# Second norm of a two-block forward pass: where the token factor is applied to the up projection

## The edit

The up projection's input is now `xT` times the norm weights alone. Its high part (ScalarE) and low part (VectorE) are written for each tile as soon as the tile's residual is final, inside the loop of the output units; `normalise(1, ...)` and `norm_split(1)` are gone. The matmuls of the norm stand inside the first two up units: both `norm_sum` after half of unit 0, `norm_spread` after half of unit 1. ScalarE copies the spread factor into `Vt`. For each of the 44 up units VectorE multiplies the result in `gb` by `Vt` into `scaled[s]` in SBUF, ahead of its split; the taps read `scaled[s]`, ScalarE's first tap too. The first four up units of f=0 stand ahead of TensorE's loop. TensorE now waits for `up_scaled` of the unit four back; at the start of f=1 unit 0 also waits for `out_read` of the last down tile (before, only the second unit of a pair did, and the first waited for the one before the last).

```diff
@@ TensorE
-            pe.wait_ge(sq_added, KD - 2)
-            norm_sum(zs[:], True, False)
-            pe.wait_ge(xsq_ready, 2 * KD)
-            norm_sum(ca[:], False, True).then_inc(xsq_used, 1)
-            norm_spread(1)
+            def ups(f, i, opening):
+                for q in range(2):
+                    for s in range(2):
+                        if not opening:
+                            pe.wait_ge(up_scaled, 4 * i + (2 * f * FF_CUT[0] + 2 * q + s - 3))
+                            if f and s == 0:
+                                pe.wait_ge(out_read, R_UP[1])
+                        else:
+                            pe.wait_ge(out_read, R_D + 5 + 2 * q + s)
+                        first = opening and q == s == 0
+                        u = unit(N_UP[f] + 4 * i + 2 * q + s, N_UP[f] + 2 * q + s, 2 * q + s, 0, H_HI, H_LO, parts=4,
+                                 ready=(h_ready, KD) if first else None, high=(hn_hi, KD) if first else None)
+                        for m in range(4):
+                            next(u)
+                            if first and m == 1:
+                                pe.wait_ge(sq_added, KD - 2)
+                                norm_sum(zs[:], True, False)
+                                pe.wait_ge(xsq_ready, 2 * KD)
+                                norm_sum(ca[:], False, True).then_inc(xsq_used, 1)
+                            elif opening and (q, s, m) == (0, 1, 1):
+                                norm_spread(1)
+                        for _ in u:
+                            pass
...
-                        pe.wait_ge(out_read, 2 * i + (R_UP[f] + q - 1))
...
+                if f == 0:
+                    ups(0, 0, True)
+                with pe.Fori(1 - f, FF_CUT[f] // 2) as i:
+                    ups(f, i, False)
@@ ScalarE
                 sc.wait_ge(out_read, R_D + j + 1)
+                sc.activation(act_a[:, H_HI + j, :], xT[:, j, :], ACT.Copy,
+                              scale=par[:, R_FFN_G + j:R_FFN_G + j + 1]).then_inc(hn_hi, 1)
...
             split(N_D + KD + 1, N_D + KD + 1)
-            norm_split(1)
+            sc.wait_ge(xrb_ready, 2)
+            sc.activation(flat(Vt), gd[:, 1, :], ACT.Copy).then_inc(xrf_kept, 1)
...
-                            sc.wait_ge(unit_done, N_UP[f] + 4 * i + 2 * q + s + 1)
+                            split(N_UP[f] + 4 * i + 2 * q + s + 2, N_UP[f] + 2 * q + s + 2)
+                            sc.wait_ge(up_scaled, 4 * i + (2 * f * FF_CUT[0] + 2 * q + s + 1))
                             dst = ((qc, kc), (vc, cx))[q][s]
-                            sc.activation(dst[:], gb[:, 2 * q + s, :], ACT.Copy,
+                            sc.activation(dst[:], scaled[s], ACT.Copy,
...
-                            split(N_UP[f] + 4 * i + 2 * q + s + 2, N_UP[f] + 2 * q + s + 2)
@@ VectorE
+                dve.wait_ge(hn_hi, KD + j + 1)
+                dve.scalar_tensor_tensor(act_a[:, H_LO + j, :], xT[:, j, :], par[:, R_FFN_G + j:R_FFN_G + j + 1],
+                                         act_a[:, H_HI + j, :].bitcast(F32), ALU.mult, ALU.subtract).then_inc(h_ready, 1)
+            split(N_D + KD + 1, N_D + KD + 1)
             dve.wait_ge(xsq_used, KD + 1)
             sum_positions()
             mean_square().then_inc(xss_ready, 1)
-            split(N_D + KD + 1, N_D + KD + 1)
-            normalise(1, R_FFN_G)
+            dve.wait_ge(xrf_kept, 1)
...
+                            dve.wait_ge(unit_done, N_UP[f] + 4 * i + 2 * q + s + 1)
+                            dve.tensor_tensor(scaled[s], gb[:, 2 * q + s, :], flat(Vt), ALU.mult).then_inc(up_scaled, 1)
+                            split(N_UP[f] + 4 * i + 2 * q + s + 2, N_UP[f] + 2 * q + s + 2)
...
-                                ins = dve.scalar_tensor_tensor(dst[:, a:T], gb[:, 2 * q + s, 0:T - a],
+                                ins = dve.scalar_tensor_tensor(dst[:, a:T], scaled[s][:, 0:T - a],
...
-                            split(N_UP[f] + 4 * i + 2 * q + s + 2, N_UP[f] + 2 * q + s + 2)
```

More of the change, by code:

```diff
@@ L278, in hybrid_block_kernel @@
         prow = Kt[:].rearrange("p c j -> p (c j)")
+        scaled = (flat(ob), flat(Yb))
         def wide(ap):
@@ L397, in hybrid_block_kernel @@
         xT_norm = sem("xT_norm")
+        xrf_kept = sem("xrf_kept")
+        up_scaled = sem("up_scaled")
         up_first = sem("up_first")
@@ L858, in down @@
                               ready=(up_lo, f * FF_CUT[0] + kh) if q == 0 and s == 1 else None)
-            for f in range(2):
-                with pe.Fori(0, FF_CUT[f] // 2) as i:
-                    for q in range(2):
-                        pe.wait_ge(out_read, 2 * i + (R_UP[f] + q - 1))
[L864 to L869, removed]
+            def ups(f, i, opening):
[21 more added lines that the diff above has]
+                            pass
+            for f in range(2):
+                if f == 0:
+                    ups(0, 0, True)
+                with pe.Fori(1 - f, FF_CUT[f] // 2) as i:
+                    ups(f, i, False)
                 with pe.Fori(0, KD // 2) as i:
@@ L1024, in norm_square, with norm_split @@
                 sc.activation(dst, src, ACT.Square, scale=gain).then_inc(xsq_ready, 1)
-            def norm_split(norm):
+            def norm_split(done):
                 for k in range(KD):
-                    sc.wait_ge(hn_ready, KD * norm + k + 1)
+                    sc.wait_ge(hn_ready, KD * done + k + 1)
                     sc.activation(act_a[:, H_HI + k, :], (qc, kc, vc)[k % 3][:], ACT.Copy).then_inc(hn_hi, 1)
@@ L1243, in _ @@
             sc.activation(flat(Vt), gd[:, 1, :], ACT.Copy).then_inc(xrb_kept, 1)
-            norm_split(2)
+            norm_split(1)
             sc.wait_ge(pads_ready, 1)
@@ L2056, in _ @@
             for k in range(KD):
-                pool.wait_ge(hn_ready, 2 * KD + k + 1)
+                pool.wait_ge(hn_ready, KD + k + 1)
                 link(pool.tensor_scalar(xT[:, k, :], xT[:, k, :], par[:, R_FIN_G + k:R_FIN_G + k + 1], None, ALU.mult))
```

## The program it belongs to

```
x = x + mix @ w_o                                  # residual, becomes final tile by tile
h = x * rsqrt(mean(x*x, over the width) + 1e-6) * norm_ffn_g
up = causal_dwconv(h @ w_up, conv_w)               # 3 taps over positions, 5632 channels
gate, val = split(up, 2816)
x = x + (silu(gate) * val) @ w_down
```

## Where the time went without the edit

| | |
|---|---|
| median of 3 runs | 1410.64 us |
| the profiled execution | 1410.36 us |
| its span, first to last instruction | 1408.5 us |
| granted TensorE clock, mean over the span | 0.987 |

### Its profile

The page is one execution under the profiler, slowest core; times in us unless marked ns, Lnnn a source line. Parts: engine busy times, 40 slices in busy tenths (PEclk is TensorE's granted clock), DMA queues, the critical chain, the costliest instruction groups (busy, mean ns, idle before and its releaser), DMA issues.

```text
span 1408.5 us, 20293 instructions
## 1 busy us (share of the span) xinstructions
PE 1349.7 (96%) x6903; PEld 1069.8 (76%) x6903; DVE 802.0 (57%) x1658; ACT 581.4 (41%) x973; POOL 259.2 (18%) x485
## 2 busy tenths in 40 slices
PE   6899999999999999999899999999997999999998
PEld 4678778787787878888688888888885767677776
DVE  4657575575755743444456553465645788943532
ACT  4445354453534532223244432344444455454522
POOL 1124041240412300001400000000042623222200
PEclk8999999999999999999899999999998999999999
DMA  5132222322223223333223323433242212222211
GB/s 153 47 90 72 73 65 62 86 68 72 68 61 88 68 71 101 89 104 90 75 76 103 89 86 93 120 90 99 66 113 74 70 45 63 58 75 60 60 46 74
DMA packets 208503, 111.46 MB, mean 79 GB/s; under 512 B 6827, under 2 KB 206794, under 8 KB 208458
## 3 DMA queue, kind: packets, MB, share of 16 engines
q1 hardware_dynamic: 208073, 110.86, 27.8%
q0 software_dynamic: 384, 0.03, 0.0%
HBM read 108.75 MB, written 2.10 MB: 79 GB/s over the span
## 4 chain that ended last, share of the span: by engine, by line
PE 74%; DVE 14%; POOL 4%; issue 4%; ACT 3%; DMA 0%; POOLq 0%; DVEq 0%; ACTq 0%
PE gb L597 60%; POOL Ue L1977 2%; POOL elt L1974 2%; PE gd L955 2%; PE gb L1006 2%; PE gd L1006 2%; PE gd L934 2%; ACT whi L1021 1%; DVE selb L1822 1%; DVE kc L1614 1%; DVE wlo L1379 1%; DVE act_a L1414 1%; DVE small L1821 1%; PE gd L609 1%; PE gd L945 1%
## 5 line engine op out<-in xcount | busy, mean ns | idle before, releaser
L597 PE MATMUL gb<-act_a,whi 128*128 128x512 f32 x2800 | 967.0, 406 | 17.8 <-DVE wlo L1379 11.0
L597 PEld LDWEIGHTS gb<-act_a,whi 128*128 128x128 f32 x2800 | 528.4, 189 | 142.2 <-issue 14.0
L597 PE MATMUL gb<-act_a,wlo 128*128 128x512 f32 x1488 | 583.3, 392 | 0.0
L597 PEld LDWEIGHTS gb<-act_a,wlo 128*128 128x128 f32 x1488 | 282.2, 190 | 56.7 <-issue 4.1
L1379 DVE TENSOR_TENSOR wlo<-raw,whi 128x1024 fp32r<-128x1024 f32 x190 | 233.9, 1231 | 137.6 <-ACT whi L1021 137.0
L1021 ACT ACTIVATE whi<-raw 128x1024 fp32r<-128x1024 f32 x212 | 222.9, 1052 | 171.3 <-PE gb L597 141.5
L597 PE MATMUL gb<-act_b,whi 128*128 128x512 f32 x304 | 109.2, 389 | 0.0
L2066 POOL TENSOR_TENSOR wlo<-raw,whi 128x1024 fp32r<-128x1024 f32 x22 | 52.7, 2397 | 146.1 <-ACT whi L1021 146.1
L597 PEld LDWEIGHTS gb<-act_b,whi 128*128 128x128 f32 x304 | 57.1, 188 | 11.9
L2032 POOL TENSOR_TENSOR zs<-zs,ca 128x512 f32<-128x512 f32 x3 | 5.4, 1786 | 322.0 <-ACT ca L1024 322.0
L1987 POOL TENSOR_TENSOR rr<-ss,rr 128x4 f32<-128x4 f32 x8 | 1.6, 200 | 287.2 <-DVE ss L1582 287.2
(11 more groups left out here) (421 smaller groups left out, 1562.7 us busy)
## 6 DMA issues: line engine op xcount, KB each, us to landing
raw<-in_w_in_dram SPq DMA_DIRECT2D x103, 512.0 KB, 3.6
raw<-in_w_up_dram SPq DMA_DIRECT2D x44, 512.0 KB, 3.7
raw<-in_w_down_dram SPq DMA_DIRECT2D x16, 384.0 KB, 3.1
raw<-in_w_down_dram SPq DMA_DIRECT2D x16, 320.0 KB, 3.1
raw<-in_w_a_out_dram SPq DMA_DIRECT2D x8, 512.0 KB, 3.5
raw<-in_w_b_out_dram SPq DMA_DIRECT2D x8, 512.0 KB, 3.5
raw<-in_w_o_dram SPq DMA_DIRECT2D x8, 512.0 KB, 3.4
raw<-in_w_out_dram SPq DMA_DIRECT2D x8, 512.0 KB, 3.5
```

The costliest lines, as they stand in the source:

```text
L597: ins = pe.matmul(gb[:, b, :], l, r, start=(first and m == 0), stop=(last and m == len(todo) - 1))
```

## Measured

Change in run time: -0.71%.

The changed kernel takes 1401.12 us (1400.72 to 1401.34, 4 runs); the kernel before took 1411.62 beside it (1410.37 to 1412.88, 4 runs). The ratio is 0.9929, with a 95% interval of 0.9917 to 0.9941: 0.7% faster, 1400.8 forecast. The profiled execution took 1401.27, span 1399.5, where 1400.6 was forecast. The medians lie 10.5 us apart and the two profiled executions 9.1, since single executions scatter: those of the kernel before by 2.5 us here.

The account below looks back on a forecast made before the run. TensorE bounds the kernel (matmuls busy 96%), with a hole before the up units. 11.07 - 1.06 - 0.24 = 9.77 us off 1410.36 gives 1400.6, median 1400.8; 1399.8 to 1402.5 at 0.65, wider range 1398.8 to 1404.2.

Parts of the forecast that it names:

- The opening: From the last output unit to up unit 2: starts at 701.24 instead of 712.31, a gain of 11.07 us.
- The power: GpSimd's operation for the second norm's factor: hidden behind TensorE's work, with 1.46 us to spare before the spread.
- Scaling and loop: The 44 added VectorE scalings in the up loop: 0.69 us each, 30.4 us more VectorE work, cost in the loop 0.
- The backlogged pair: VectorE's pair of up units after the opening: takes 9.95 against 10.90 us, catching up 0.9 a pair.
- Reading SBUF, the taps should fall to 0.693 each: VectorE's taps in the up loop: shorter when reading SBUF, saving 88 x 0.055 = 4.8 us of VectorE work.
- some 1.5 us of slack a pair: VectorE's spare time in each pair of up units, from the serial chain against TensorE's 10.90 us.
- f=0 to f=1: First up unit of f=1 waits for the last down tile's addition: a loss of 1.06 us, bounds 0.9 to 1.3.
- Last up unit to the down units of f=1: End of f=1's up units: late low part and splits delay the down units, loss 0.24 us, bounds -0.5 and +0.6.
- Both stalls: Down units of f=1: second unit's last depth tile loses 0.18 us; third starts 7.49 after the last up unit's end.
- The clock did not fall: Rival: TensorE's clock falls anyway, in the opening or at the new f=1 wait, costing 4.6 us, 1405.4; chance 0.08.
- The hole was not moved: Rival: the factor comes late and unit 2 and later units stall another 3 us, 1403.8; chance 0.12.
- VectorE as the bound: Rival: in the up loop 0.95 us more a pair keeps the backlog, 1.4 cancels the gain; 1.6 gives 1415.1; chance 0.05.

Follow-up runs that it names:

- experiment 2: The changed kernel with sums and spread of the second norm back ahead of up unit 0, early tiles and output scaling kept: 1407.52 us, ratio 0.9975.
- experiment 11: The kernel before the change, with VectorE's low split of up unit 1 held until GpSimd's second-norm power is done: 1411.36 us, one run.
- experiment 5: The changed kernel with VectorE's two taps multiplied by the constant 0.5 instead of each channel's convolution weight: 1400.1 us, one run.
- experiment 1: The changed kernel with up units 0 and 1 of f=1 each waiting only for the addition that frees their bank: 1400.06 us, ratio 0.9928.
- experiment 9: The changed kernel with each gate unit's scaling done three times, two more VectorE operations a pair: 1413.83 us, ratio 1.0027.
- experiment 4: The changed kernel with every scaling, gate and value, done twice, two more VectorE operations a pair: 1400.51 us, ratio 0.993.
- experiments 6: The changed kernel with VectorE's low split of up unit 1 moved back behind the mean square: 1401.59 us, one run.
- experiment 8: Experiment 7's kernel with VectorE's weight split in the third norm held until GpSimd's two powers are done: 1398.4 us, ratio 0.9909.
- experiment 7: Experiment 1's kernel with up unit 2's splits ahead of the factor copy and first scaling, first four units outside the loops: 1400.85 us, ratio 0.9922.

## Afterwards

### Why the prediction was right

**The opening.** Forecast a gain of 11.07, measured 10.89. *Out* came 0.79 later in the profile after; moved by that, the forecast has the sums at 690.81, the copy of the factor at 699.15 and up unit 2 at 702.03, and the rows have 691.10, 699.19 and 702.14. The working by single results, and not by idle time (6.49), is what gave this number. By its parts: of 10.89, 7.0 is cover and clock and 3.9 the rest (experiment 2). The rest is 4.6 for tiles that are ready and 0.9 for the collision on GpSimd (0.94 in experiment 11), less 1.5 for the work that now stands ahead of the sums and the factor.

**The power** was taken at 1.94, as the earlier trace rows had it, and measured 1.02. The move of the split ahead of the sums was in the change, and I priced it only where it is on ScalarE and VectorE, not by what ran beside GpSimd. It changed nothing in the sum, because the power had 1.46 us to spare.

**Scaling and loop.** 0.69 forecast, 0.684 and 0.691 measured. The backlogged pair was forecast at 9.95 and takes 10.17, and TensorE waits for no low split in the loop after up unit 2. The term that failed is the taps: "Reading SBUF, the taps should fall to 0.693 each". They stayed at 0.749. The earlier trace rows did show it: its row of 693 has no `par` among its inputs, the tap in the earlier trace rows has. I put the difference down to PSUM, experiment 5 to the factor. The prediction gave two taps 1.5 (2.4 to 3.9, 7.77 to 9.25) and they take 1.64, which is 0.3 a pair and accounts for the 0.2 between 9.95 and 10.17; it was hidden by slack. How 9.95 was worked out the prediction doesn't show: its serial chain has "some 1.5 us of slack a pair", which would be 9.4.

**f=0 to f=1.** Forecast a loss of 1.06, measured 1.24 in the trace and 1.38 by taking the wait away: right in kind and place, and a little small. The forecast counted the addition's end and the hand-over, not that the first matmul behind a wait (0.49 against 0.39 in the rows above) is late as well.

**Last up unit to the down units of f=1.** Forecast 0.24. *Down 1* to *last 1* is 0.33 longer; with the wait at f=1 taken away (experiment 1), *last 0* to *last 1* as a whole is 0.24 longer than before (164.26 against 164.02), as forecast. Both stalls are where they were forecast:

```profile
1003.98 0.50 PE L600 MATMUL gb<-act_a,whi 128*128 128x512 f32 x1 [0.31 <-DVE act_b L1761]
...
1005.23 0.50 PE L600 MATMUL gb<-act_a,whi 128*128 128x512 f32 x1 [0.27 <-DVE wlo L1398]
```

The third unit starts 7.64 after the last up unit's end (997.59), 7.25 before, 7.49 forecast.

**The rest.** The sum was forecast at 9.77, and the spans of the profiled executions differ by 9.00 (their times by 9.09). The 0.77 between them is these terms (+0.18, +0.21, +0.09), 0.01 in the down units of f=0, and +0.79 ahead of *out* with -0.46 and -0.05 behind *last 1*. The four stages of the change alone give 9.28; the +0.79 and the -0.46 are nothing that the change does. In the third norm the spread took 3.32 at a mean clock of 0.59, 3.78 at 0.50 before, and in experiment 1 that stage is back at 11.73.

**The rivals.** The clock did not fall after the change; that it can was shown by experiment 2, with 5.1 to 8.6 expected and 7.0 measured. The hole was not moved. VectorE as the bound did not happen, and experiment 9 shows that mechanism to be real and how far off it is. The forecast put it at 1.4 us a pair from costing the whole gain; by experiment 9 it needs 0.7 on the gate's side to cost at all, and 1.2 there costs more than the gain. What the rival had wrong is that it counted the work of a pair and not its place: 1.2 more a pair costs nothing in the total when half of it stands at the value unit (experiment 4), and 12.7 when all of it stands at the gate. The slack there is 0.73, not 0.95, and the price was too low: 22 x (1.19 - 0.73) is 10.1, and by stages it was 13.4.

### What to carry to other kernels

Where a factor for each token follows a matrix product, product and factor commute: the product can start on raw tiles as they become final, and the reduction, its columns and its power hide inside the first units, if the engine that scales has slack in each unit. Count that slack on every engine that takes part in a pair, the one that only waits too, since one more operation was free in a place where VectorE stood for ScalarE and pushed every pair back in another. When sums move, wait for the one result that frees the bank, not for the last of all.

### What the runs showed of the hardware

- GpSimd's power on 128x4 takes 1.02 us alone and 1.93 when VectorE runs its 1024-column split (two inputs in SBUF) from before its start (experiments 6, 8 and 11). On a chain that leads over GpSimd each such pair costs 0.9 to 1.0 (0.94 in experiment 11, 1.02 in experiment 8).
- On VectorE a factor for each partition costs 0.06 us at 512 columns (0.749 against 0.687), and 0.11 more for two taps when its address is worked out in the loop (1.64 against 1.53, experiment 7). PSUM as a source costs nothing there: two taps took 1.64 out of it before and take 1.64 from SBUF now.
- Behind the wait of 3.7 us for GpSimd (experiment 2) TensorE's clock was at 0.50 and was back at 1.00 in the stretch from 699; the idle time of 1.09 us at f=1 left it at 1.00 (stretch of 880 to 895 in the changed kernel).
